# Hybrid RG-LRU and gated-MLP layer: the mixing products moved ahead of the next head's conv input on TensorE

### Which function is being tuned?

```python
zx = project(x, sh_x, sc_x, norm_g, w_in)            # rmsnorm, modulation, @ w_in (1024 x 5120)
xa, ga, u, v, gb = split_proj(zx)                    # 5 slices of 1024 columns
xc = short_conv(xa, conv_w, conv_b)                  # depthwise, 4 taps
y_l = rglru_bidir(xc, ...)                           # 2 directions: 2 gates by 128x128 products, exp, sqrt, scan
vn = layernorm(gelu(v)) * ln_g + ln_b
mixed = einsum('gpq,bnqgc->bnpgc', w_s, vn chunks) + b_s
y_s = gelu(u) * mixed
out = rmsnorm(x + g_x * (concat(y_l * silu(ga), y_s * silu(gb)) @ w_out))
```

### Which lines change?

In heads 0 to 6 TensorE does both halves of `mix` right after the last half of `u`, and then all three pieces of the next head's `xa`; before, two pieces stood ahead of `mix` and one behind. In the allocation order the first four requests follow the new order, so `mix` and the first two `xa` pieces exchange their bank pairs: `mix` now waits for gate pieces 9 and 10, `xa` 0 and 1 for gate piece 11 and `u` 1. The third `xa` piece still takes the pair of `mix` 0. Head 7 is as it was, and so are the other engines' programs.

```diff
@@ HEAD_ALLOC
             if h == 7:
                 return a + mix
-            return a + [("xa", h + 1, 0), ("xa", h + 1, 1)] + mix + [("xa", h + 1, 2)]
+            return a + mix + [("xa", h + 1, i) for i in range(3)]
@@ pe_program
                 pe_half(e, "u", h, 1, 1, 1, d_ru).then_inc(p_u)
-                if h < 7:
-                    pe_xa(e, h + 1, 0)
-                    pe_xa(e, h + 1, 1)
                 if h == 0:
                     e.wait_ge(v_vh, 16)
                 pe_mix(e, h, 0)
                 pe_mix(e, h, 1)
                 if h < 7:
-                    pe_xa(e, h + 1, 2)
+                    for i in range(3):
+                        pe_xa(e, h + 1, i)
```

### What did one profiled run look like?

The page is one execution under the profiler, slowest core; times in us unless marked ns, Lnnn a source line. Parts: engine busy times, 40 slices in busy tenths (PEclk is TensorE's granted clock), DMA queues, the critical chain, the costliest instruction groups (busy, mean ns, idle before and its releaser), DMA issues.

```text
span 598.4 us, 7577 instructions; the slowest of 8 cores (592.9 to 598.4 us)
## 1 busy us (share of the span) xinstructions
PE 479.7 (80%) x2498; PEld 236.3 (39%) x2498; DVE 440.2 (74%) x438; ACT 369.4 (62%) x374; POOL 135.8 (23%) x137
## 2 busy tenths in 40 slices
PE   0303699999998989979989799897993279999993
PEld 0303454554444444444443444434441134444441
DVE  1202489997338999999999999999996932775554
ACT  1303475642599899899998998999989100221111
POOL 3100232322010135162170431612305000110001
PEclk9998699999998999989999899999896879999998
DMA  7999995300242317525349852351008920675422
GB/s 136 196 198 231 229 219 134 36 0 9 28 43 21 35 19 102 67 45 58 32 67 107 100 61 26 59 48 18 36 1 259 265 74 0 214 234 171 163 97 105
DMA packets 55749, 59.02 MB, mean 99 GB/s; under 512 B 40224, under 2 KB 40224, under 8 KB 55584
## 3 DMA queue, kind: packets, MB, share of 16 engines
q0 software_dynamic: 43904, 22.29, 32.4%
q1 hardware_dynamic: 11808, 36.26, 18.3%
HBM read 69.28 MB, written 13.63 MB: 139 GB/s over the span
## 4 chain that ended last, share of the span: by engine, by line
PE 61%; DVE 15%; DMA 10%; issue 7%; ACT 3%; another core or an unknown queue 2%; POOL 2%; DVEq 0%; POOLq 0%; ACTq 0%
PE ps L803 20%; PE ps L847 18%; PE ps L782 8%; DMA adaW<-ada_w 7%; PE ps L792 7%; PE ps L833 5%; DVE xc L530 4%; DVE ti L543 3%; DMA ti<-w_out 3%; PE ps L860 2%; DVE ps L603 2%; DVE gub L598 2%; ACT ti L412 1%; DVE V L610 1%
## 5 line engine op out<-in xcount | busy, mean ns | idle before, releaser
L803 PE MATMUL ps<-xmT,wr 128*128 128x512 bf16 x768 | 174.5, 378 | 4.2 <-ACT ti L412 4.2
L803 PEld LDWEIGHTS ps<-xmT,wr 128*128 128x128 bf16 x768 | 73.5, 97 | 94.4 <-issue 8.9
L792 PE MATMUL ps<-xmT,wr 128*128 128x388 bf16 x384 | 72.4, 348 | 20.0 <-DVE V L610 20.0
L530 DVE SCALAR_TENSOR_TENSOR xc<-ps,par,xc 128x770 f32<-128x770 f32 x72 | 72.0, 1016 | 5.0
L260 POOL DMA_DIRECT2D wr<-w_in x32 | 30.5, 952 | 161.6 <-PE ps L803 150.2
L792 PEld LDWEIGHTS ps<-xmT,wr 128*128 128x128 bf16 x384 | 39.0, 103 | 51.3 <-issue 28.0
L782 PE MATMUL ps<-W,xmT 128*128 128x512 bf16 x256 | 57.5, 383 | 1.1 <-DVE Bt L655 0.7
L520 ACT ACTIVATE gub<-tr 128x1024 f32<-128x1024 f32 x8 | 8.5, 1057 | 71.2 <-DVE tr L752 71.2
L543 DVE SCALAR_TENSOR_TENSOR ti<-ti,xc 128x2307 f32<-128x2307 f32 x16 | 40.2, 2547 | 11.1 <-ACT ti L412 11.1
L860 PE MATMUL ps<-ystg,xs 128*128 128x128 f32 x144 | 22.4, 321 | 31.2 <-DVE xs L639 16.5
L346 POOL TENSOR_TENSOR ti<-ti 128x1024 f32<-128x1024 f32 x14 | 33.1, 2362 | 58.0 <-DVE gub L598 58.0
(11 more groups left out here) (97 smaller groups left out, 717.3 us busy)
## 6 DMA issues: line engine op xcount, KB each, us to landing
xin<-x SPq DMA_DIRECT2D x16, 512.0 KB, 11.2
wr<-w_in POOLq DMA_DIRECT2D x32, 256.0 KB, 4.7
out<-tr SPq DMA_DIRECT2D x16, 512.0 KB, 3.1
adaW<-ada_w POOLq DMA_DIRECT2D x3, 2048.0 KB, 33.6
gub<-x SPq DMA_DIRECT2D x8, 512.0 KB, 4.7
a<-x SPq DMA_DIRECT2D x8, 512.0 KB, 5.0
yspill<-ystg SPq DMA_DIRECT2D x12, 256.0 KB, 2.0
xmT<-yspill SPq DMA_DIRECT2D x5, 512.0 KB, 14.0
```

Source lines behind the costliest of these rows:

```text
L530: e.scalar_tensor_tensor(out=xcp, in0=src[:, :, tp:tp + 385], scalar=par[:, P_CW + h * 4 + tp:P_CW + h * 4 + tp + 1], in1=xcp, op0=ALU.mul ...
L792: m = e.matmul(pslice(c + b * 512, 388), lhsT=wr[:, k * 128:(k + 1) * 128], rhs=xmT[:, k * XP + o:k * XP + o + 388], start=(k == 0), stop= ...
L803: m = e.matmul(pslice(c + b * 512, 512), lhsT=wr[:, slot * 1024 + k * 128:slot * 1024 + (k + 1) * 128], rhs=xmT[:, k * XP + o:k * XP + o + ...
```

### How long did it take before?

| | before |
|---|---|
| time, median of 3 | 601.95 us (601.85 to 602.06) |
| profiled execution, its own time | 599.98 us |
| its span, slowest core | 598.4 us (cores 592.9 to 598.4) |
| TensorE busy | 479.7 us, 80% |
| VectorE busy | 440.2 us, 74% |
| ScalarE busy | 369.4 us, 62% |
| GpSimd busy | 135.8 us, 23% |
| chain that ended last | PE 61%, DVE 15%, DMA 10%, issue 7%, ACT 3% |

### What happened to the run time?

The kernel needs nearly the same time, 0.25% less.

| | before | after |
|---|---|---|
| time, median of 10 runs each | 602.09 us | 600.45 us |
| ratio after / before, 95% interval | | 0.9975 (0.9966 to 0.9985) |
| profiled execution, its own time | 599.98 us | 600.33 us |
| its span, slowest core | 598.4 us | 598.7 us |
| VectorE, first gating product of head 0 to that of head 7: median of 8 cores | 278.46 us | 277.13 us |

The account below looks back on a forecast made before the run. VectorE was taken to bound the kernel where the change acts; 0.65 us in head 0 plus 0.7 us of short waits made 1.35 us, plus about 0.1 us lost overlap: 600.5 us, 8 times in 10 between 599.4 and 601.7 us.

Parts of the forecast that it names:

- Which engine bounds the heads: From the second head on, VectorE runs almost without a gap, about 39 us a head; TensorE and ScalarE have slack.
- The term of head 0: In head 0, VectorE's 3.3 us gain at the mixing products shrinks to about 0.65 us, as ScalarE's second tap is unchanged.
- the conv pieces on TensorE slip by 1 us: On TensorE, the conv pieces come 1 us later but still land before their taps.
- The term of the short waits: Between 200 and 500 us, VectorE's two waits for the mixing products, 0.7 us together, should all go.
- lost overlap: At VectorE's two short waits, about 0.1 us more gain.
- The sum reaching the end undiminished: In the last head, VectorE's gating products release GpSimd, which issues the w_out load; all shifts together, keeping the whole gain.
- The bank pairs: The conv pieces' new bank pairs come free, with last gate and second u half, before they are wanted.
- The way to a slower end: TensorE's clock falls before the third conv piece in more heads; with second tap late in three, about 603.5 us; slower 0.07.

### Why was the prediction right in its sum, with two terms off by 0.1 us?

**The main cause.** The change takes away VectorE's waits for the mixing products: one of 3.33 us in head 0, on every core, and two short ones (0.7 us together) in heads 3 and 5, on the three cores of 8 that had them. Apart from 2.10 us in head 0, which stay, VectorE has no other gap of more than about 0.5 us from there to the last head. It also sets when the load of w_out that the output stage needs is under way: 12.17 to 12.19 us after the first gating product of head 7, on every core of both kernels. Most of the 3.33 us comes back at once as a wait for ScalarE's second tap, the part of the next head's convolution that ScalarE does for its second piece (2.22 us). That this tap cuts the gain was shown by moving it 4.6 us earlier: the first head-to-head step fell from 43.83 to 41.55 us with the change, and stayed at 44.4 to 44.7 us without it. That the order of the products and not their banks carries the gain was shown by the new order with the old bank pairs: 277.12 to 277.15 us on the stretch, as the change's 277.13.

**Which engine bounds the heads** was forecast as VectorE, at about 39 us a head. After the change its last three steps are 38.75, 38.76 and 38.75 us on most cores, with no wait of more than 0.5 us in them. This held.

**The term of head 0** was forecast as about 0.65 us, what is left of 3.3 us when the second tap ends; the rows that it was read from give 0.71 us (188.86 less 188.15). On the five cores with the shorter step before, where VectorE's cast of the convolution's result to bf16 took 1.36 us, it was 44.36 - 43.83 = 0.53 us. The convolution started 6.9 us after the second gating product, forecast 6.85, and its second piece 12.4 us after it, forecast 12.25; the step was sized 0.1 us too high. On the other three cores the step fell by 0.84 to 0.95 us. The excess, 0.31 to 0.42 us, has a reason that the prediction didn't have: on these three VectorE's cast had taken 1.69 to 1.80 us, beside the issue of a load by GpSimd. The kernel before, core 5:

```profile
183.40 4.24 PE L792 MATMUL ps<-xmT,wr 128*128 128x388 bf16 x16 [2.61 <-DVE V L610]
...
195.09 0.87 POOL L260 DMA_DIRECT2D wr<-w_in  x1 [6.02 <-PE ps L803]
195.44 1.69 DVE L537 CAST xcb<-xc 128x2307 bf16<-128x2307 f32 x1 [0.17 <-DVE xc L530]
```

The kernel after, core 1:

```profile
191.50 0.87 POOL L260 DMA_DIRECT2D wr<-w_in  x1 [6.03 <-PE ps L803]
...
195.55 1.36 DVE L537 CAST xcb<-xc 128x2307 bf16<-128x2307 f32 x1 [0.17 <-DVE xc L530]
```

The prediction had the conv pieces on TensorE slip by 1 us. That is so for the first two. The third had waited 2.61 us for VectorE to free its banks and then took 4.24 us instead of 2.80; it now follows the others without a gap (48 products in 8.07 us), and ends 4.2 us earlier against VectorE's second gating product. So TensorE is done earlier with the weights that the load overwrites, the load is issued 4 us ahead of the cast, and the cast takes 1.36 us again.

**The term of the short waits**, two waits for the mixing products in heads 3 and 5, was forecast as 0.7 us, with 0.1 us more for lost overlap, for which it gave no row. Between the two profiled slowest cores the steps that held them went from 39.61 to 39.18 and from 39.24 to 38.76 us, 0.91 us together. It was 0.1 us too small. But only three cores had these waits. On the others the gain was smaller: from 278.06 us, the lowest stretch of before, to 277.13 us it is 0.9 us, of which 0.34 us is again a cast (the one for head 2: 1.72 us before, 1.36 after). On the three it was 1.7 to 1.9 us.

**How far the sum was luck.** Over the median core 1.33 us was measured in the stretch and 1.45 us forecast. But the forecast stands for no single core: cores without the short waits gained from 0.9 us on, cores with them up to 1.9 us, and both gains hold casts that the forecast left out. The waits were read rightly; that the sum came within 0.1 us is in part luck.

**The sum reaching the end undiminished.** The medians of all runs are 1.64 us apart, and the ratio gives 1.5 us (0.9 to 2.0), which fits 1.33 us. On the profiled cores the w_out load started 1.09 us earlier and lasted 1.28 us longer, in one execution of each kernel. Whether the change has a part in that length was not tested; the kernel before with only the second tap moved had 17.4 to 19.5 us, as long as the change's 17.4 to 19.3.

**The two halves apart.** With the new order in head 0 alone the time fell by 0.11%, with it in heads 1 to 6 alone by 0.12%, and with both by 0.25%, each to about 0.1 percentage points. These add up. The median stretches don't: 0.3 and 0.4 us apart, 1.3 us together. With head 0 alone, six cores of 8 hand the lead back in heads 3 and 5, at waits for mixing products that still come late (0.39 us each on a core looked at; three cores had them before). With heads 1 to 6 alone there is no such wait, but six of the 8 cores have casts of 1.64 to 1.77 us. The prediction had added the terms as if they were independent.

**The bank pairs** were forecast to come free in time. They do, and the old ones would have too: with them each half of the mixing products waits 0.3 to 0.4 us, and both are still done before VectorE asks.

**The way to a slower end**, a clock that falls in more heads, didn't come about here: the third conv piece took over 4 us instead of 2.80 in 30 of 56 places before (7 heads, 8 cores) and in 24 after. It is real in this kernel, though, at another place: with the second tap moved earlier on top of the change, the granted clock fell to 0.62 over 8 us of head 1 on one core, eight products took 2.7 to 3.6 us instead of 1.89 four or five times on each of seven cores, and these seven lost the 2.3 us that the first step had won. The one core on which none did kept them.

### What carries over to other kernels?

Price a removed wait at the engine that bounds the stage, and then follow that engine's next few instructions: each has a second condition, and the latest of those keeps the rest of the wait (here 3.33 us became 0.5). Do it on several cores: the short waits stood on three of 8. A lead is kept only if every later wait of the same kind goes too: with head 0 alone mended, six cores of 8 met it again in heads 3 and 5. An earlier bottleneck engine asks its neighbours for banks earlier, and the new gaps may cost TensorE its clock: the earlier second tap won 2.3 us in the first step of every core and had lost it on seven cores of 8 by the end.

### What did the runs show of the hardware?

- A cast on VectorE (128x2307, f32 to bf16, both in SBUF) took 1.36 to 1.37 us alone. In the kernels before and after, where GpSimd had begun to issue a load of w_in (0.87 us) 0.24 to 0.52 us ahead of the cast, the cast took 1.80 down to 1.52 us: it ended 2.03 to 2.04 us after the issue had begun. Where the issue had begun only 0.10 to 0.18 us ahead, or began 0.15 to 0.18 us after the cast, the cast took 1.36 to 1.37 us, as alone. In the kernel before, on core 5, the issue ran from 195.09 to 195.96 us and the cast began at 195.44 us. The Trainium skill, page "SBUF — State Buffer", section "Who interferes with whom", says that casts can enter a mode in which VectorE needs the port pair that it shares with GpSimd, and that whichever of the two issues first has the pair for its whole instruction while the other is blocked. The trace agrees in direction for the late casts, though that cast lost 0.33 us, less than the 0.52 us for which it overlapped the issue; the casts 0.10 to 0.18 us behind an issue lost nothing.
- TensorE's granted clock fell on one core and stayed on another of the same kernel after nearly the same gaps (0.71 and 2.30 us against 0.58 and 2.07 us): eight products 128x512 took 3.57 us where they took 1.89 us. After the same gap of 2.6 us in head 0 of the kernel before, the third conv piece took 4.24 us on core 5 and 2.79 us on core 1. What decides between the two was not isolated. The Trainium skill, page "TensorE: Matmul & The Clock Gate", Part 1, says that the clock has two levels, 1.2 and 2.4 GHz. These durations, 3.57 against 1.89 us, are nearly a factor of two apart and agree.
- Cores of one kernel fall into patterns that repeat to about 0.1 us. After the change six cores had a stretch of 277.10 to 277.16 us, and two had 278.04 and 278.16 us. On these two the casts for heads 2, 3 and 5 took 1.52 to 1.80 us beside loads issued by GpSimd. With the old bank pairs none of the 14 cores read was in the slower pattern. Whether that is the pairs' doing or chance was not told apart.
